# Trunk kernel on eight cores: a third tile projected before attention, larger K and V store rings, and queries projected one phase after keys

## What was changed

Tile 2 is projected in full, except for Q, before attention begins. For the first 24 evictions each of K and V (tiles 0 to 2) the rings are 16 K and 6 V buffers; the extra 8 and 4 lie in the space of Wbch, the convolution's input weights, which are loaded over them later. Within a tile own rows come first for tiles below 4, and the gates of tile t - 1 are worked out inside the projection of tile t. The first segment loads move from the projection of tile 1 to that of tile 2. The fill of phase p projects K and V of tile p + 3 and Q of tile p + 2 (before: all of tile p + 2), and the halo of the convolution comes first in phase 1. The output projection's norm parameters, residual rows and first two mixer tiles are loaded in phase 5's fill instead of phase 6's, the latter into the space of xth and Wq.

```diff
--- before.py
+++ after.py
@@ -328,7 +328,11 @@
         off = A.t(1, 'off')
         ordm = A.t(128, 'ordm')
         onesf = A.t(128, 'onesf')
+        A.off = R0 + 14848 + 7168
         Wbch = [A.t(768, 'Wbch') for _ in range(8)]
+        xvst = [Tile(S, arena, Wbch[0].lo + i * 1024, Wbch[0].lo + (i + 1) * 1024, 'xvst') for i in range(4)]
+        xkst = [Tile(S, arena, Wbch[0].lo + 4096 + i * 256, Wbch[0].lo + 4352 + i * 256, 'xkst') for i in range(8)]
+        vring, kring = vst + xvst, kst + xkst
         zt = [A.t(520, 'zt') for _ in range(2)]
         ctm = [A.t(512, 'ctm') for _ in range(2)]
         btm = [A.t(512, 'btm') for _ in range(2)]
@@ -337,10 +341,11 @@
         chl = A.t(64, 'chl')
         A = Area(R0 + 14848, R0 + 29696)
         Wo0 = [A.t(512, 'Wo0') for _ in range(8)]
+        gb0 = [A.t(1024, 'gb0') for _ in range(2)]
         Z0 = [A.t(1024, 'Z0') for _ in range(3)]
         xb0 = [A.t(512, 'xb0') for _ in range(3)]
         mixt = [A.t(2048, 'mixt') for _ in range(2)]
-        gb0 = [A.t(1024, 'gb0') for _ in range(2)]
+        mixe = [Tile(S, arena, XT0 + 6144 - 2048 * i, XT0 + 8192 - 2048 * i, 'mixe') for i in range(2)]
 
 
         RB = R0
@@ -414,10 +419,10 @@
         S.add('dve', lambda e: e.memset(mhalf.f[:, 0:1], -0.5), writes=[mhalf.k()])
         S.add('dve', lambda e: e.memset(onesb.b, 1.0), writes=[onesb.k()])
         S.add('dve', lambda e: e.memset(carry.f[0:64, 0:1], 0.0), writes=[carry.k()])
...
         for i in range(2):
             S.add('pool', lambda e, i=i: e.memset(qsl[i].b[64:70, :], 1.0), writes=[qsl[i].k('c')])
         S.add('sp', [lambda e, r=r: e.dma_start(out=KT_s[:, 67 + r, :], in_=onesrow.b[0:8, :]) for r in range(3)],
@@ -450,15 +455,15 @@
             return bk, bkk
 
         def k_evict(t, ab, hp, bk, bkk):
-            ks = kst[cnt['k'] % 8]
+            ks = kring[cnt['k'] % 16] if cnt['k'] < 24 else kst[cnt['k'] % 8]
             cnt['k'] += 1
             hx = 2 * t + ab
             S.add('dve', lambda e: e.tensor_copy(out=ks.b, in_=bk), reads=[bkk], writes=[ks.k()])
             S.add('sp', lambda e: e.dma_start(out=KT_s[2 * hp:2 * hp + 2, 0:64, hx * 512:(hx + 1) * 512], in_=ks.b),
-                  reads=[ks.k()], writes=[('KTd', t, ab, hp)], dkey=('kst', ks.lo))
+                  reads=[ks.k()], writes=[('KTd', t, ab, hp)], dkey=('kst', ks.lo) if ks in kst else ('row', xkst.index(ks)))
 
         def v_evict(t, ab, b, bk, bkk):
-            vt = vst[(cnt['v'] // 2) % 2]
+            vt = vring[(cnt['v'] // 2) % 6] if cnt['v'] < 24 else vst[(cnt['v'] // 2) % 2]
             bb = cnt['v'] % 2
             cnt['v'] += 1
             vo = vt.b3(8, 256).rearrange("p (h two) (b c) -> p h two b c", two=2, c=128)
@@ -469,7 +474,7 @@
             if bb == 1:
                 blk = ab * 4 + b - 1
                 S.add('sp', lambda e: e.dma_start(out=V_s[:, t, :, blk:blk + 2, :].rearrange("h p b c -> p h (b c)"), in_=vt.b3(8, 256)),
-                      reads=[vt.k(0), vt.k(1), vt.k('o')], writes=[('Vd', t, ab, b // 2)], dkey=('vst', vt.lo))
+                      reads=[vt.k(0), vt.k(1), vt.k('o')], writes=[('Vd', t, ab, b // 2)], dkey=('vst', vt.lo) if vt in vst else ('aTt', xvst.index(vt) % 2, xvst.index(vt) // 2))
 
         def src_of(t, ab):
             return (XO[t].b3(8, 512), xo_keys(t)) if ab == 0 else (xth.b3(8, 512), [xth.k()])
@@ -539,6 +544,8 @@
             S.add('sp', lambda e: e.dma_start(out=QC_s[:, t].rearrange("r p c -> p r c"), in_=q3[0:64]), reads=[qp.k()], writes=[('QC', t)], dkey=('qc', t % 2))
             S.add('sp', [lambda e, r=r: e.dma_start(out=KT_s[:, 64 + r, t * 1024:(t + 1) * 1024], in_=KC_s[r, t].rearrange("(h b) c -> h (b c)", b=8)) for r in range(3)],
                   reads=[('KC', t)], writes=[('KTc', t)], dkey=('kcc', t % 2))
+
+        def gates_c(t):
             qs = qsl[t % 2]
             assert t < 2 or att['qt'] > t - 2
             S.add('sp', lambda e: e.dma_start(out=qs.b3(8, 512)[67:70, :, :], in_=QC_s[:, t].rearrange("r (h two b) c -> r h two (b c)", two=2, b=4)[:, :, 0, :]),
@@ -557,36 +564,39 @@
                 for i in range(4):
                     k_evict(0, 0, i, *kb[i])
                     v_evict(0, 0, i, *vb[i])
-                yield from f_group(t, 0)
-            elif t == 1:
-                yield from f_group(t, 0)
-                yield from k_groups(t, 0)
-                gates_a(0)
-                yield from v_groups(t, 0)
-                yield 1
-                gates_b(0)
-                for n in range(AHEAD):
-                    load_seg(n)
-            if t == 2:
-                gates_a(1)
-            yield from f_group(t, 1)
-            if t >= 2:
-                yield from f_group(t, 0)
-            gates_load(t)
-            if t == 2:
-                yield 1
-                gates_b(1)
-            yield from k_groups(t, 1)
-            yield from v_groups(t, 1)
-            if t + 1 < 8:
-                xth_load(t + 1)
-            if t >= 2:
-                gates_a(t)
-                yield from k_groups(t, 0)
-                yield 1
-                gates_b(t)
-                yield from v_groups(t, 0)
+            own_first = t < 4
+            for part in ((0, 1) if own_first else (1, 0)):
+                if part == 0:
+                    if t > 0:
+                        yield from f_group(t, 0)
+                        yield from k_groups(t, 0)
+                        gates_a(t - 1)
+                        yield from v_groups(t, 0)
+                        yield 1
+                        gates_b(t - 1)
+                        if t <= 2:
+                            gates_c(t - 1)
+                        if t == 2:
+                            for n in range(AHEAD):
+                                load_seg(n)
+                    else:
+                        yield from f_group(t, 0)
+                    if not own_first:
+                        gates_load(t)
+                else:
+                    yield from f_group(t, 1)
+                    if own_first:
+                        gates_load(t)
+                    yield from k_groups(t, 1)
+                    yield from v_groups(t, 1)
+                    if t + 1 < 8:
+                        xth_load(t + 1)
+            if t < 2:
+                yield from q_groups(t)
+
+        def q_tile(t):
             yield from q_groups(t)
+            gates_c(t)
 
 
         deferred = []
@@ -750,34 +760,46 @@
 
         ln1 = LNOut(Z0, xb0, gb0, xown, None, x1_s, 'x1', X1, 2)
 
+        def mix_tile(t):
+            return mixe[t] if t < 2 else mixt[t % 2]
+
         def mix_load(t):
-            m = mixt[t % 2]
+            m = mix_tile(t)
             S.add('sp', lambda e: e.dma_start(out=m.b3(8, 512), in_=mixT_s[:, t * 512:(t + 1) * 512].rearrange("(c p) t -> p c t", p=128)),
-                  reads=[('mixa', t), ('mixc', t)], writes=[m.k()], dkey=('mixt', t % 2))
+                  reads=[('mixa', t), ('mixc', t)], writes=[m.k()], dkey=('gb1', t) if t < 2 else ('mixt', t % 2))
 
         def out_weights():
             for k in range(8):
                 w_load(Wo0[k], w_out0[k * 128:(k + 1) * 128, :], ('wo', k % 4))
-            yield 0
-
-        def out_start():
-            drain_tag(('conv', 0))
-            drain_tag(('conv', 1))
             load_gb(gb0, mix_g[0:1, :], mix_b[0:1, :], 'gb0')
             ln1.load()
             mix_load(0)
             mix_load(1)
-            yield 24
+            yield 0
+
+        def out_start():
+            drain_tag(('conv', 0))
+            drain_tag(('conv', 1))
+            mix_load(2)
+            mix_load(3)
+            yield 0
+
+        def gates_last():
+            gates_a(7)
+            yield 8
+            yield 8
+            gates_b(7)
+            gates_c(7)
 
         def out_block(g):
             t, b = g // 4, g % 4
-            m3 = mixt[t % 2].b3(8, 512)
+            m3 = mix_tile(t).b3(8, 512)
             drain_tag(('ln', (g + 1) % 3))
             ln1.load()
             for hf in range(2):
-                bk, bkk = yield from group(lambda c: m3[:, c, b * 128:(b + 1) * 128], lambda c: Wo0[c].b[:, hf * 512:(hf + 1) * 512], [mixt[t % 2].k()] + [w.k() for w in Wo0])
+                bk, bkk = yield from group(lambda c: m3[:, c, b * 128:(b + 1) * 128], lambda c: Wo0[c].b[:, hf * 512:(hf + 1) * 512], [mix_tile(t).k()] + [w.k() for w in Wo0])
                 ln1.half(g, hf, bk, bkk)
...
         run(proj(0))
         xo_load(2)
         run(proj(1))
+        xo_load(3)
+        run(proj(2))
 
         def fill_of(ph):
             if ph == 0:
-                return proj(2), 176 + 2
+                return chain(proj(3), q_tile(2)), 161 + 32
             if ph == 1:
-                return chain(proj(3), halo(), conv(0)), 176 + 96 + 9
+                return chain(halo(), conv(0), proj(4), q_tile(3)), 9 + 96 + 161 + 32
             if ph <= 3:
-                return chain(proj(ph + 2), conv(ph - 1)), 176 + 96 + 1
```

(20 more changed lines are left out.)

## The program it belongs to

```python
def forgetting_attention(q, k, v, log_f):
    c = cumsum(log_f, axis=1)                      # per head, over the sequence
    def block(q_blk, c_blk, p_blk):                # 128 queries
        s = einsum('bhqd,bhkd->bhqk', q_blk, k) * scale
        s = s + c_blk[..., :, None] - c[..., None, :]
        s = where(p_blk[:, None] >= pos[None, :], s, -inf)
        return einsum('bhqk,bhkd->bhqd', softmax(s, axis=-1), v)

def fox_conv_mixer(x, w_in, b_f, conv_w, w_out):
    q, k, v, f_logit, b_gate, c_gate, h = split(x @ w_in)
    log_f = log_sigmoid(f_logit + b_f)
    attn = forgetting_attention(q, k, v, log_f)
    conv = short_conv_mixer(h, b_gate, c_gate, conv_w)
    return concatenate([attn, conv], axis=-1) @ w_out

x = layer_norm(ALPHA * x + fox_conv_mixer(x, ...))
x = layer_norm(ALPHA * x + swiglu(x, w_in, w_out))
```

## The kernel as it stood

| | |
|---|---|
| time before, median of 3 | 3991.19 us (3981.15 to 4063.51) |
| profiled execution, its own time | 3986.0 us |
| its span (slowest core, core 2) | 3984.4 us |
| spans of the 8 cores | 3954.1 to 3984.4 us |
| TensorE (PE) busy | 3775.4 us, 95% of the span |
| VectorE (DVE) / ScalarE (ACT) / GpSimd (POOL) busy | 1587.2 / 1445.7 / 465.6 us |
| idle of PE just before its instructions | 194.7 us |
| DMA | 488.02 MB, mean 122 GB/s |

### Profiler output for the unedited kernel

One profiled execution on the slowest core, in us unless ns is written; L12 is line 12 of the kernel. 1 busy time (PEld: TensorE's weight loads), 2 busy tenths in 40 slices (PEclk: granted clock), 3 DMA queues, 4 the chain that ended last, 5 costly groups with the idle time before them and its releaser, 6 DMA issues.

```text
span 3984.4 us, 56611 instructions; the slowest of 8 cores (3954.1 to 3984.4 us)
## 1 busy us (share of the span) xinstructions
PE 3775.4 (95%) x18402; PEld 1742.8 (44%) x18402; DVE 1587.2 (40%) x2439; ACT 1445.7 (36%) x1880; POOL 465.6 (12%) x453
## 2 busy tenths in 40 slices
PE   6598999999999999999999999989999999999998
PEld 2344444444444444444444444444444444444443
DVE  3463433323323366542122235556666221221655
ACT  0265677777777777711111100012222111111000
POOL 2000000000000022210000012234443000000111
PEclk9799999999999999999999999999999999999999
DMA  7654345353452478753333268853335333222664
GB/s 127 141 125 107 97 113 131 100 127 99 108 131 84 132 210 228 200 130 80 72 85 82 71 141 226 227 131 92 100 103 126 89 78 73 69 54 85 201 191 134
DMA packets 411305, 488.02 MB, mean 122 GB/s; under 512 B 128434, under 2 KB 278770, under 8 KB 409076
## 3 DMA queue, kind: packets, MB, share of 16 engines
q1 hardware_dynamic: 386332, 418.08, 37.5%
q0 software_dynamic: 24688, 66.32, 10.4%
HBM read 377.17 MB, written 148.64 MB: 132 GB/s over the span
## 4 chain that ended last, share of the span: by engine, by line
PE 79%; DVE 7%; DMA 4%; issue 4%; SPq 2%; POOL 2%; ACT 2%; DVEq 0%; POOLq 0%; ACTq 0%
PE bpair L205 79%; POOL arena L673 2%; DVE arena L667 1%; DVE arena L698 1%; DVE arena L670 1%; SPq L457 1%; ACT arena L1134 1%; DMA arena<-KT_s 1%; SPq L471 1%; DVE arena L715 1%; DMA arena<-mixT_s 1%; DMA arena<-w_in 1%; DMA V_s<-arena 1%; DVE arena L853 0%; DMA arena<-xTown 0%
## 5 line engine op out<-in xcount | busy, mean ns | idle before, releaser
L205 PE MATMUL bpair<-arena 128*128 128x512 bf16 (+4 forms) x18402 | 3775.4, 367 | 194.7 <-DMA arena<-KT_s 35.5
L205 PEld LDWEIGHTS bpair<-arena 128*128 128x128 bf16 (+2 forms) x18402 | 1742.8, 98 | 2226.8 <-issue 300.2
L900 ACT ACTIVATE arena<-bpair 128x1024 bf16<-128x1024 f32 (+3 forms) x1152 | 1047.2, 952 | 452.8 <-PE bpair L205 447.2
L972 DVE TENSOR_TENSOR arena<-bpair,arena 128x512 bf16<-128x512 f32 x352 | 243.1, 691 | 936.6 <-PE bpair L205 935.8
L971 ACT ACTIVATE arena<-bpair 128x512 bf16<-128x512 f32 x352 | 210.2, 597 | 1021.5 <-PE bpair L205 997.9
L673 POOL TENSOR_TENSOR arena<-arena 128x1 f32<-128x1 f32 x160 | 198.2, 1239 | 1183.2 <-DVE arena L672 1183.2
L698 DVE SCALAR_TENSOR_TENSOR arena<-arena,bpair 128x512 f32<-128x512 f32 x256 | 174.7, 685 | 364.7 <-PE bpair L205 358.9
L853 DVE RECIPROCAL arena<-arena 64x128 f32<-64x128 f32 x256 | 221.2, 911 | 5.8
L715 DVE SCALAR_TENSOR_TENSOR arena<-arena 128x1024 f32<-128x1024 f32 x128 | 164.4, 1284 | 69.9 <-POOL arena L673 69.7
L711 DVE SCALAR_TENSOR_TENSOR arena<-arena 128x1024 f32<-128x1024 f32 x128 | 163.2, 1275 | 0.2 <-issue 0.2
L667 DVE BATCH_NORM_STATS2 arena<-arena 128x6 f32<-128x512 f32 x160 | 110.8, 692 | 87.1 <-ACT arena L1134 77.7
(11 more groups left out here) (60 smaller groups left out, 495.1 us busy)
## 6 DMA issues: line engine op xcount, KB each, us to landing
arena<-V_s SPq DMA_DIRECT2D x288, 256.0 KB, 4.4
x_s<-arena SPq DMA_DIRECT2D x96, 512.0 KB, 3.1
arena<-x_s SPq DMA_DIRECT2D x96, 512.0 KB, 4.5
aT_s<-arena SPq DMA_DIRECT2D x172, 256.0 KB, 2.5
arena<-KT_s SPq DMA_DIRECT2D x288, 140.0 KB
arena<-aT_s SPq DMA_DIRECT2D x32, 1152.0 KB, 7.8
arena<-ffn_w POOLq DMA_DIRECT2D x44, 512.0 KB, 5.9
V_s<-arena SPq DMA_DIRECT2D x32, 512.0 KB, 7.4
```

Source lines behind the costliest of these rows:

```text
L205: return lambda e: e.matmul(out, lhsT=lhsT, rhs=rhs, start=start, stop=stop, skip_group_check=True)
L900: S.add('act', lambda e: e.activation(out=pT[idx % 3].b3(2, 512)[:, :, c0:512], in_=bp[:, :].rearrange("p (u t) -> p u t", u=2)[:, :, c0:5 ...
L972: S.add('dve', lambda e: e.tensor_tensor(out=at.b[:, hf * 512:(hf + 1) * 512], in0=bu, in1=sgt.b, op=ALU.mult), reads=[buk, sgt.k()], writ ...
```

## Expected

TensorE was taken to bound the kernel where the change acts, except in the first 200 us, so only its idle time could go: 57 - 20 - 5 = 32 us saved, 3991 - 32 = 3959 us, range 3936 to 3986.

## On the chip

The kernel needs nearly the same time, 0.46% less.

The changed kernel takes 3972.84 us (median of 13 runs), the kernel before 3988.8 us; the ratio is 0.9954, interval 0.9934 to 0.9974, so 18 us (10 to 26) of 3989 are saved. (Ratios leave disturbed executions out, medians do not, so a saving is given as the distance of the ratio from 1, times 3989.) The profiled execution took 3972.19 us, its slowest core, core 2 again, 3970.6 us.

A forecast was written before the change was run, and what follows sets the result against it.

The forecast's parts named there:

- 28 us from the start: Before and as attention begins: K segment waits (34.7 us) and V eviction waits (13.6 us) touched, about 20 us of stalls remaining.
- The wait for K segments would go behind tile 2's projection: Attention's start: first segments load behind tile 2's independent matmuls, touching 34.7 us of waits, 23.3 behind four K stores.
- Six V buffers would save 13.64 us.: Projection at the start: six V buffers instead of two should remove most of the 13.64 us waiting for V evictions.
- The mixer rows would save 8.38 us.: Output projection: its first wait for mixer rows, 8.38 us, goes, since the load begins a phase earlier.
- 20 us of stalls would remain or come back.: Start and attention's beginning: added stores and loads, beside the convolution's weights, leave or bring back about 20 us of stalls.
- The forecast's strongest way to the other side: Before attention: third tile's transfers fill the DMA engines, TensorE idles there instead, weight loads starve segment loads; about 4005 us.
- 5 us for fills counted too long.: Phase ends: fills counted 16 units too long leave some eight steps without fill, paced by ScalarE's exponentials; about 5 us lost.

## Review

### Why the prediction was right in its number and wrong in its account

The time, 3972.84 us, lies in the range of 3936 to 3986, and the direction is right. The saving is 18 us where 32 was forecast, and it comes from another place. That the number fell inside the range is in part luck: the forecast counted on 28 us from the start (48.3 us of waits less 20 that would return), which gave less than nothing, and some 8 us in phases 0 and 1 that it had not counted stood in.

**Main cause.** Most of the gain, as far as the runs can tell, comes from loading the output projection's first inputs in phase 5. Done alone on the kernel before, this saves 13.6 us (6.8 to 20.3) of the whole change's 18 (10 to 26). Taken out of the changed kernel it leaves a ratio of 0.9993, though that variant loaded four mixer tiles at once and overstates it. With the whole change, TensorE's idle time in phases 5 and 6 falls from 16.4 to 9.2 us on core 3 and by 9.3 to 10.4 us on cores 1, 5 and 7. The other two moves nearly cancel on core 3. Idle in phases 0 and 1 falls from 19.9 to 11.8 us, among it waits for Q's evictions (3.4 to 1.4 us), for attention's reciprocal (2.7 us) and for the gates (1.6 us); that fits the reordered fill, but no run took it apart. The start, where the forecast put its gain, lost: idle from launch to the end of query tile 0 rose from 69.6 to 78.2 us on core 3 and from 75.8 to 79.6 us on core 2, the slowest.

**The wait for K segments would go behind tile 2's projection (34.7 us of the 57).** This step failed. The waits rose from 34.7 to 45.4 us, and a wait of 10.7 us for the gates joined them. The largest wait, 23.3 us, had been read rightly as SyncE's being held by four K stores, but not why those took 28.83 us: nine cast loads had been issued by GpSimd at that moment. With eight of them, the convolution's weights, spread over later steps of the kernel before, the same stores took 11.69 us, the wait 5.35 us, and 16 us were saved. The change kept cast loads beside stores and put more stores ahead of attention: pairs of V stores took 17.74 and 12.19 us to issue where input loads began with them, and 5.23 us without. The first segment load was issued at 171 us. Issuing it earlier only moved the wait (gates and first segment 10.7 + 27.3 us, then gates and fourth segment 20.8 + 33.4 us), since the fourth segment's load stood behind tile 2's stores in SyncE's queue all the same.

**Six V buffers would save 13.64 us.** As a wait it went: the waits for V evictions fell from 17.3 to 0.5 us. In time little of it is left: with the small rings put back into the changed kernel it stood at 0.9962 of the kernel before, against 0.9954, and the waits for K segments and gates were 10.6 us shorter. Part of what a deeper ring saves is waited for again at the next thing in the same queue.

**The mixer rows would save 8.38 us.** This step held. Alone it was worth 13.6 us (6.8 to 20.3), and 8.38 lies inside. The traces show what can be added to the wait itself: the waits for the layer norm's vector work in phases 5 and 6 fell from 6.5 to 3.2 us, for a reason that no run isolates, and the matmuls after the wait had run at a granted clock of 0.50, some 3 us by estimate, of which about half came back after a wait of 1.8 us at 1351 us. These loads also held the segment load behind them in SyncE's queue (7.76 us to issue), but that cost next to nothing: TensorE waited 0.8 us for K segments in these two phases.

**20 us of stalls would remain or come back.** Wrong in size: at the start all 48.3 us (34.7 + 13.6) came back, in another form, with 3 to 10 us more by the core. The forecast's strongest way to the other side, "TensorE idles as long before attention as it did inside it", is what happened there; it did not make the kernel slower since phases 1, 5 and 6 gave more than it took.

**5 us for fills counted too long.** Not seen: idle in phases 2 to 4 went from 13.4 to 12.5 us.

Whether the issuing queue or the transfers behind it set the start is partly settled. With the 24 K stores of tiles 0 to 2 issued from ScalarE's queue the kernel stood at 0.9933, some 8 us better, and the K and gates waits fell by 27 us, but ScalarE was then held in the same way and V evictions waited 16.9 us. This fits an engine's being held at an issue while earlier transfers are under way, whichever engine issues, and a second queue helping by letting gates and segments pass; what exactly holds the engine no run shows.

The Trainium skill, "DMA: Bandwidth & Descriptors", section "Issuing engines are not separate DMA queues", says that spreading the issue over engines saves only the sequencer's time, "which is usually small relative to the DMA itself". That the wait came back on ScalarE agrees with the first half. The second does not hold at this start: in the changed kernel one V store took up to 14.57 us to issue, where the median V store up to 260 us landed 10.8 us after its issue.

Open: why one core of a neighbouring pair is 20 us or so longer than the other (3984.4 us on core 2 and 3960.2 us on core 3 before). The traces say where: before, 14.7 us of that had arisen by the end of phase 6 (1699.2 and 1684.5 us), after, 3.6 of 18.8 us; the rest arises behind attention, where the diff changes nothing. The slowest core also had more idle time to lose: up to the end of phase 6 it had idled 133.0 us before, core 3 119.3. A kernel with both late weights and early output loads was not tried.

### What to carry to other kernels

When a store's issue takes many times its usual time, look at what other queues began at the same moment before moving the work around it: here spreading eight weight loads gave 16 us by itself. A deeper ring removes the wait that names it, but if the next consumer depends on the same queue, much of the wait reappears there. A wait that ends in a run of matmuls can cost more than its length: look at the granted clock behind it (0.50 after the wait of 8.38 us here, some 3 us).

### What the runs showed of the hardware

Issuing a transfer is not cheap when others are under way: a V store of 512 KB took 0.37 us of SyncE's time after 260 us and up to 14.57 us at the start (changed kernel); a K store of 128 KB 0.5 us and up to 20.87 us (kernel before). In the changed kernel SyncE's issues filled 86 of the 100 us from 100 to 200, and the DMA engines' mean busy share was only 0.58 there, so a share well below 1 does not mean that issuing is free. With the K stores on ScalarE's queue, that one was held in the same way (three K stores in 20.93 us).

After an idle time of 8.38 us TensorE's granted clock was 0.50, down from 1.00; it was 1.00 again in 1384 to 1388 us, with the matmuls running since 1376.9.
